# RWKV-7 recurrence on one core: the state steps of one chunk group move into the turn of the next group, and two groups are worked on per turn in matched order

## The chip, the cores and the metric

The kernel runs on 1 core of one Trainium2 chip. The metric is device time in microseconds (us) of one execution. The engines are named as in the profile: PE (TensorE, matmuls), PEld (its weight loads, which overlap PE), DVE (VectorE), ACT (ScalarE), POOL (GpSimd) and SP (SyncE, which here issues loads). Each engine works through its own instructions in order, and engines wait for each other on semaphores.

## What is computed

Four layers: RWKV-7, neighbourhood attention, S5, RWKV-7. The change is in the recurrence of the two RWKV-7 layers (the first and the fourth). It runs the same recurrence in two directions over 1,280 tokens (256 of context, 1,024 latent), for 16 heads of 64:

```python
def _rwkv7_step(state, inp):
    r, w, k, v, kk, a = inp
    sa = jnp.einsum("dbhvk,dbhk->dbhv", state, kk)
    state = (state * w[..., None, :] - sa[..., None] * (kk * a)[..., None, :]
             + v[..., None] * k[..., None, :])
    return state, jnp.einsum("dbhvk,dbhk->dbhv", state, r)
...
    _, y = lax.scan(_rwkv7_step, s0, (shared(r), to_scan(decay), to_scan(k_dir),
                                      shared(v), shared(kk), to_scan(iclr)))
    y = y[0] + _seg_flip(y[1], n_ctx, 1)
```

The backward direction reads the context reversed and then the latent tokens reversed. Afterwards each head's output is normalised (mean, variance), scaled, given a bonus term of r, k and v, and multiplied by a gate. All of it is float32.

## The kernel before

`rwkv_recur` takes the 1,024 channels as 8 tiles (`KT`) of 128 channels, two heads each. A tile's 1,280 tokens are 20 chunks of 64, and 5 groups of 4 chunks (256 tokens). A tile is done in two parts.

1. **Five turns** of `window` (L1946 to L2066 on PE, an inner loop at L2093, run 5 times from the same code). A turn turns one group into chunk maps, for both directions: score products, an inverse by repeated squaring (the `product` calls, L1892), and from it `TT` (state to state), `KHs` (what a chunk adds to the state), `QT` (what a query reads of the state) and the chunk's own outputs. The maps of a group are finished in the next turn (`transitions` and `local_outputs` on PE, `carried` and `queries` on DVE, `outputs` on ACT). All maps of all five groups are kept.
2. **The stretch between turns** (L2130 to L2193 on PE). Here the 20 state steps run for both directions: `step(n)` is two small matmuls per direction for the new state (L2106), two for the outputs it gives (L2119), and a DVE instruction per direction (L2720) that the next step waits for. Between the steps PE does the finishing of this tile's outputs (`head_sums` L1864, `widened` L1869, `token_sums` L390) and the preparation of the next tile (`lora` L1860). `add_forward` and `add_backward` (L2728, L2736) add the outputs of the states to `y`.

Both directions of one turn belong to the same tokens. The order of work on each engine is the order in which it is written; there is no scheduler. DVE, ACT and POOL have their code written out for all eight tiles. PE has two nested loops: over tiles (L2089), and over the turns of a tile (L2093). In a turn, an fp32 `matmul` call appears in the trace as two weight loads and two matmuls, a transpose as one of each. The turn's 422 calls, 14 of them transposes, are so 830 matmuls and 830 weight loads (the x counts of the rows below), and with its waits, counters and the branch 1,685 PE instructions. The stretch between turns has 1,354. `PROJECT_FILL` puts 96 empty semaphore instructions into PE's code ahead of the fourth layer's recurrence.

Of the kernel before, what the change touches and what calls it, by code (L numbers as in the profile page):

```python
# [1563 lines left out]
PROJECT_FILL = (0, 96)  # L1564


def rwkv_project(nc, k, j, dd, hid, mod_layer):
# [20 lines left out]
    with Phase(nc) as es:  # L1588
# [143 lines left out]
STEPS_BACK = [c for s in ((0, NCTX // C), (NCTX // C, NCH)) for c in reversed(range(*s))]  # L1732


def rwkv_recur(nc, k, j, o):
# [3 lines left out]
    y, t1, t2, y2, V2, G2 = (take(T) for _ in range(6))  # L1739
    w2t, par = take(4, P), take(NPAR)  # L1740
    TT, KHs, QT, pc = take(NW2, M), take(NW2, M), take(NW2, M), take(NW2, 8)
    tmp = t1[:, 0:4 * W2].rearrange("p (a b) -> p a b", b=W2)
    tmq = t2[:, 0:4 * W2].rearrange("p (a b) -> p a b", b=W2)
    ops, raw, v_win = take(4, 2, W2), take(3, 2, W2), take(W2)
    Vt, KB, RH = take(2, P), take(2, 4 * P), take(8, P)
    rk_post = k.arena.tensor[:, k.arena.at:k.arena.at + 2 * T]
    A0, A1, B1, Ya, Yb = (take(M) for _ in range(5))
    wide_post = k.arena.tensor[:, k.arena.at:k.arena.at + T]
    NT, M1, BF = take(M), take(M), take(2, M)
    B0, F = BF[:, 0, :], BF[:, 1, :]  # L1750
    gate_post = k.arena.tensor[:, k.arena.at:k.arena.at + T]
    M3, M4, _ = take(M), take(M), take(T - 2 * M)
# [4 lines left out]
    r2, k2 = rk_post[:, 0:T], rk_post[:, T:2 * T]  # L1757
# [9 lines left out]
    BESIDE = [6, 6, 6, 6, 5, 7, 7, 4, 5, 5, 7, 7]  # L1767
    AHEAD = [6, 4, 5, 0, 1, 2, 3, 6, 4, 4, 5, 5]
    KK_BANK, MEAN_BANK, BONUS_BANK, SCALE_BANK = (6, 4, 5), (4, 5, 4), (6, 4, 5), (6, 4, 5)
    KK_AHEAD, MEAN_LAST, BONUS_LAST, SCALE_LAST = (0, 1, 2), (0, 1, 2), (3, 4, 5), (0, 1, 2)  # L1770
    OUT_BANK = (7, 3, 2, 3, 7)

    def lora_bank(banks, i):
        which, s, c = PIECES[i]
        a, b = CHUNKS[c]
        at = W2 * s if c == 2 else 0
        return bank[banks[i]][:, at:at + b - a]
# [16 lines left out]

    with Phase(nc) as es:
# [6 lines left out]
        y_copied, mean_mm, mean_ev, post_sq, var_mm, var_ev, post_root, post_small, post_wide, scale_mm = (sem(n) for n in  # L1802
            ("y_copied", "mean_mm", "mean_ev", "post_sq", "var_mm", "var_ev", "post_root", "post_small", "post_wide", "scale_mm"))
        bonus_in, bonus_mm, bonus_ev, gate_sig, gated, scale_ev, post_done = (sem("bonus_in"), sem("bonus_mm"), sem("bonus_ev"),
            sem("gate_sig"), sem("gated", 1), sem("scale_ev", 3), sem("post_done"))
# [3 lines left out]
         f4_mm, z4_mm, f5_mm, gh_mm, tt_mm, yq_mm) = (sem(n + "_mm") for n in  # L1809
            ("x", "xt", "x2", "x2t", "x4", "f1", "m", "f2", "m4", "kv", "di", "kb", "z", "zt", "w", "z2", "z2t",  # L1810
             "f4", "z4", "f5", "gh", "tt", "yq"))
# [4 lines left out]
        f0_flip, f3_mm, f0_ready, y2_ready, yzt_ready, m3_summed = sem("f0_flip"), sem("f3_mm"), sem("f0_ready"), sem("y2_ready"), sem("yzt_ready"), sem("m3_summed", 1)  # L1816
        gh_ev, gh1_ev, zeroed = sem("gh_ev", 1), sem("gh1_ev", 1), sem("zeroed")
        s_mm, s_ev = ([sem(f"{n}{d}") for d in range(2)] for n in ("s_mm", "s_ev"))
        y_mm, y_ev = sem("y_mm"), sem("y_ev", 2)
# [3 lines left out]
        def _(sp):  # L1823
# [6 lines left out]
            def post_loads(dsts, first, e, off, seen):  # L1830
                for n, dst_ in enumerate(dsts):
                    sp.dma_start(dst_, dram_tile(k.proj, e + ((first + n) * KT + off))).then_inc(seen, 16)

            def turn(e, before, after):
                sp.wait_ge(post_done, e + 1)
                post_loads((V2, G2), 2, e, before, post_vg_in)
                sp.wait_ge(rk_used, e + 1)
                sp.wait_ge(v_used, e + 1)
                tile_loads(e, after)
                sp.wait_ge(f5_mm, e * NW2 + NW2)  # L1840
                post_loads((r2, k2), 0, e, before, post_rk_in)
# [3 lines left out]
            turn(0, 0, 1)  # L1845
            with sp.Fori(1, KT - 1) as e:
                turn(e, -1, 1)
            turn(KT - 1, -1, 0)
            sp.wait_ge(post_done, KT + 1)
            post_loads((V2, G2), 2, KT - 1, 0, post_vg_in)  # L1850
            sp.wait_ge(scale_mm, 3 * KT)
            post_loads((r2, k2), 0, KT - 1, 0, post_rk_in)
# [3 lines left out]
        def _(pe):  # L1856
            def lora(banks, i):
                which, s, c = PIECES[i]
                a, b = CHUNKS[c]
                PE.matmul(lora_bank(banks, i), w2t[:, 2 * which + s, :], hid[:, which, a:b], start=True, stop=True).then_inc(lora_mm, 1)  # L1860
# [11 lines left out]
            def scores(out, l, r, cross=0):  # L1872

                for d in range(2):
                    for g in range(2):
                        for hh in range(2):
                            for c in range(2):
                                at = (2 * g + c) * C
                                last = PE.matmul(part_of(out, c ^ (hh & cross), hh, g, d), ops[HP[hh], l, d, at:at + C],  # L1879
                                                 ops[HP[hh], r, d, at:at + C], start=True, stop=True)  # L1880
                return last

            def product(out, l, r, t, stay=0):


                for d in range(2):
                    for g in range(2):
                        for hh in range(2):
                            for c in range(2):
                                src, dst = c ^ (hh & t), c ^ (hh & (t + 1 + stay))  # L1890
# [13 lines left out]
            def transfers():  # L1904
# [4 lines left out]

            def gains(some):  # L1910
                for g, d, q in some:
                    for c, cp, hh, hp in tiles:
                        PE.matmul(bank[4 + c][hp, (4 + q) * C:(5 + q) * C], kt(cp, q, hp), Vt[cp, g, hp], start=True, stop=False)
# [3 lines left out]
                return last  # L1917

            def transitions():
                transfers()  # L1920
                gains(pairs).then_inc(tt_mm, 1)

            def local_outputs():
                for g in range(2):
                    for c, cp, hh, hp in tiles:
                        PE.matmul(bank[2 + c][hp, g * C:(g + 1) * C], Vt[cp, g, hp], part(M3, c, hh, g, 0), start=True, stop=False)
                    for d in range(2):
                        for c, cp, hh, hp in tiles:
                            PE.matmul(bank[2 + c][hp, g * C:(g + 1) * C], RH[cp, hh * 4 + g * 2 + d, C:2 * C],
                                      part(M4, c, hh, g, d), start=False, stop=(d == 1))  # L1930
                for g, d, q in pairs:
                    for c, cp, hh, hp in tiles:
                        last = PE.matmul(bank[2 + c][hp, (2 + q) * C:(3 + q) * C], RH[cp, hh * 4 + q, 0:C],
                                         part(M4, c, hh, g, d), start=True, stop=True)
                last.then_inc(yq_mm, 1)

# [6 lines left out]
            def window(it, late, scored):  # L1943
# [7 lines left out]
                pe.wait_ge(gh1_ev, it + 1)  # L1951
# [4 lines left out]
                pe.wait_ge(x2t_ev, it + 1)  # L1956
                hold(k, pe)
                product(low[0], B1, B0, 1).then_inc(x4_mm, 1)

                pe.wait_ge(nt_ev, it + 1)  # L1960
                pe.wait_ge(m3_summed, it + 1)
                hold(k, pe)
# [1025 lines left out]
```

## Time and profile before

| | us |
|---|---|
| median of 3 runs | 6585.77 (6576.9 to 6588.91) |
| the profiled execution | 6586.94 |
| its span, first to last instruction | 6585.1 |
| one turn of a tile, but the first | 19.31 |
| the first turn of a tile | 28.35 |
| last turn's end to the next tile's first product | 48.05 |

PE is busy for 5664.8 us of the span (86%), DVE for 45%, ACT for 31% and POOL for 29%. A row of a stretch gives, for each engine, its busy time in us and in brackets the number of its instructions, then the granted share of TensorE's clock (1.00 is 2.4 GHz, 0.50 is 1.2 GHz), the busy share of the DMA engines and GB/s. A row of the timeline gives start, duration, engine, source line, operation and shape, the count of merged instructions, and in square brackets how long the engine was idle before it and what ended that; "issue" is idle time in which it waited for nothing that the profile shows.

### The profile page before, as it was taken

The page shows a single profiled execution, that of the slowest core. Times are in us where ns is not written, and L with a number is a line of the kernel's source. Part 1 is how long each engine was busy: PE and PEld are TensorE (multiplying, and loading weights), DVE is VectorE, ACT ScalarE, POOL GpSimd, SP SyncE. Part 2 cuts the span into 40 slices and gives each one's busy share as a digit, 9 for nine tenths or more (in the row PEclk, how much of TensorE's full clock was granted, in tenths as well). Part 3 has the DMA queues.
Part 4 walks back from the last instruction along what each step waited for, and adds up shares of the span by engine and source line. Part 5 has one row for each costly group of instructions (what it writes and reads, how often), then busy time and mean ns, then how long its engine had stood idle before and what let it go on. Part 6 is the DMA issues. An engine that isn't in the chain of part 4 may idle for free. (4 is left out here: it accounts for less than half of the span.)

```text
span 6585.1 us, 214206 instructions
## 1 busy us (share of the span) xinstructions
PE 5664.8 (86%) x92672; PEld 3800.7 (58%) x92672; DVE 2987.2 (45%) x6387; ACT 2064.0 (31%) x3451; POOL 1881.3 (29%) x2006
## 2 busy tenths in 40 slices
PE   5999788888887899977888885698999788888887
PEld 4555577777774455445554553544454577777773
DVE  7100366666663233145534367522300466666661
ACT  3000245454451311133422132311100354544440
POOL 4452144444441335100002631000000344444440
PEclk9999999999998999988899998899999899999998
DMA  3222100001112222122212237522111001100002
GB/s 128 102 91 82 46 31 31 31 31 35 41 39 76 106 94 78 49 85 62 66 47 92 95 96 95 128 72 85 65 65 74 35 31 44 36 35 31 31 31 93
DMA packets 192661, 425.81 MB, mean 65 GB/s; under 512 B 24385, under 2 KB 108225, under 8 KB 192193
## 3 DMA queue, kind: packets, MB, share of 16 engines
q1 hardware_dynamic: 157440, 322.85, 16.4%
q10 hardware_dynamic: 34752, 96.51, 3.7%
q8 instruction: 318, 5.21, 0.3%
q14 instruction: 151, 1.23, 0.1%
HBM read 313.41 MB, written 105.87 MB: 64 GB/s over the span
## 5 line engine op out<-in xcount | busy, mean ns | idle before, releaser
L382 PE MATMUL ps<-arena 128*128 128x512 f32 x4544 | 1683.7, 532 | 60.2 <-ACT arena L336 18.4
L382 PEld LDWEIGHTS ps<-arena 128*128 128x128 f32 x4544 | 862.2, 190 | 877.4 <-issue 808.9
L1892 PE MATMUL ps<-arena 64*64 64x64 f32 x35840 | 735.8, 225 | 173.1 <-issue 76.4
L158 POOL TENSOR_TENSOR arena<-arena 128x512 f32<-128x512 f32 (+1 forms) x360 | 338.9, 958 | 1697.1 <-DMA arena<-w_mod 1686.9
L1892 PEld LDWEIGHTS ps<-arena 64*64 64x64 f32 x35840 | 642.5, 137 | 246.7 <-issue 232.2
L2297 ACT COPY arena<-ps 128x512 f32<-128x512 f32 (+1 forms) x880 | 536.3, 626 | 415.8 <-PE ps L1892 407.6
L2442 POOL TENSOR_TENSOR arena<-arena 128x256 f32<-128x256 f32 (+1 forms) x320 | 316.4, 996 | 813.2 <-DVE arena L2683 530.4
L540 PE MATMUL ps<-arena 128*128 128x512 f32 (+1 forms) x1152 | 422.9, 527 | 18.3 <-ACT arena L336 18.3
L2367 POOL MEMSET arena<- 128x1280 f32 (+4 forms) x22 | 15.1, 741 | 1330.8 <-POOLq L88 1330.8
L161 POOL TENSOR_TENSOR arena<-arena 128x256 f32<-128x256 f32 (+2 forms) x504 | 377.9, 762 | 51.2 <-issue 0.2
L1703 ACT COPY arena<-ps 128x1280 f32<-128x1280 f32 (+1 forms) x64 | 75.1, 1173 | 964.1 <-PE ps L382 749.0
L1625 DVE SCALAR_TENSOR_TENSOR arena<-arena 128x1280 f32<-128x1280 f32 (+1 forms) x80 | 118.1, 1549 | 555.6 <-PE ps L382 477.1
L2559 DVE TENSOR_TENSOR arena<-ps,arena 128x512 f32<-128x512 f32 x486 | 319.1, 686 | 88.7 <-PE ps L1879 43.3
L540 PEld LDWEIGHTS ps<-arena 128*128 128x128 f32 x1152 | 219.8, 191 | 211.2 <-issue 200.0
L1686 PE MATMUL ps<-arena 128*128 128x512 f32 (+1 forms) x640 | 259.3, 567 | 66.4 <-DVE arena L1647 66.4
L466 DVE SCALAR_TENSOR_TENSOR arena<-ps,arena 128x1024 f32<-128x1024 f32 (+1 forms) x56 | 50.5, 937 | 481.5 <-PE ps L382 481.5
L1860 PE MATMUL ps<-arena 128*128 128x512 f32 (+1 forms) x432 | 225.1, 626 | 43.1 <-DMA arena<-rw_par 36.8
L629 DVE RECIPROCAL arena<-arena 128x1280 f32<-128x1280 f32 x16 | 130.5, 8153 | 275.0 <-ACT arena L589 275.0
L2630 DVE TENSOR_TENSOR arena<-ps,arena 128x512 f32<-128x512 f32 x240 | 165.4, 689 | 173.6 <-ACT arena L2297 105.3
L2720 DVE SCALAR_TENSOR_TENSOR arena<-ps,arena 128x64 f32<-128x64 f32 x576 | 135.7, 277 | 230.5 <-PE ps L2106 220.4
L1686 PEld LDWEIGHTS ps<-arena 128*128 128x128 f32 x640 | 124.0, 195 | 200.4 <-issue 182.8
L1879 PE MATMUL ps<-arena 64*64 64x64 f32 x8832 | 193.0, 223 | 38.3 <-DVE arena L2630 15.0
(267 smaller groups left out, 9763.8 us busy)
## 6 DMA issues: line engine op xcount, KB each, us to landing
arena<-proj SPq DMA_DIRECT2D x158, 640.0 KB, 5.1
proj<-arena ACTq DMA_DIRECT2D x80, 640.0 KB, 3.8
arena<-w_mod SPq DMA_DIRECT2D x96, 512.0 KB, 7.5
arena<-rw_w SPq DMA_DIRECT2D x68, 512.0 KB, 3.4
xres<-arena ACTq DMA_DIRECT2D x24, 640.0 KB, 6.1
arena<-na_w_in SPq DMA_DIRECT2D x24, 512.0 KB, 3.6
arena<-x SPq DMA_DIRECT2D x16, 640.0 KB, 6.4
arena<-xres SPq DMA_DIRECT2D x16, 640.0 KB, 6.1
```

Of the source, the lines that this page charges most:

```text
L158: self.nc.gpsimd.tensor_tensor(out, strip[:, c:c + n, :], self.k.cond[:, c:c + n, s:s + 1].to_broadcast([P, n, P]), ALU.mult)
L161: self.nc.gpsimd.tensor_tensor(out, a, b, ALU.add)
L382: last = nc.tensor.matmul(k.ps[:, 3 * u + n, 0:b - a], w[:, c * P:(c + 1) * P], src[:, c, a:b], start=(c == 0), stop=(c == KT - 1))
L540: last = PE.matmul(k.ps[:, 3 * (s % 2) + n, 0:b - a], strips_[:, s % 2, c * P:(c + 1) * P], h[:, c, a:b], start=(c == 0), stop=(c == KT - 1))
L1686: last = nc.tensor.matmul(k.ps[:, 3 * u + m, 0:b - a], strips_[:, u, c * P:(c + 1) * P], xs[0][:, c, a:b], start=(c == 0), stop=(c == KT - 1))
L1860: PE.matmul(lora_bank(banks, i), w2t[:, 2 * which + s, :], hid[:, which, a:b], start=True, stop=True).then_inc(lora_mm, 1)
L1879: last = PE.matmul(part_of(out, c ^ (hh & cross), hh, g, d), ops[HP[hh], l, d, at:at + C], ops[HP[hh], r, d, at:at + C], start=True, stop= ...
L1892: last = PE.matmul(part_of(out, dst, hh, g, d), part(l, src, hh, g, d), rhs, start=True, stop=True)
L2297: SC.copy(out, in_).then_inc(ev, 1)
L2442: return GP_.tensor_tensor(eighths(out), eighths(in_), k.eye2.unsqueeze(1).to_broadcast([P, out.shape[1] // C, C]), ALU.add)
L2559: return V.tensor_tensor(out.rearrange("p (h g q) -> p h g q", h=2, g=2), in_.rearrange("p h (g q) -> p h g q", g=2), flat(mask).unsqueeze ...
L2630: return V.tensor_tensor(out.rearrange("p (h q c) -> p h q c", h=2, c=C), in_.rearrange("p h (q c) -> p h q c", c=C), k.eye2.unsqueeze(1). ...
```

## The change

The step loop leaves the stretch between turns. In a turn, PE, DVE and ACT now also run the four state steps of the group before (`step(0)` to `step(3)`, 8 matmul calls a step, 32 a turn), for both directions, and the two directions of a turn are different groups: forward group n beside backward group 0, 4, 3, 2, 1. So only one group's maps are kept (`TT`, `KHs`, `QT`, `Rk`). Outputs are added to `y` where the group is touched first, and through `yt` and POOL (`second_outputs`) where it is touched again.

With it come: `local_outputs` kept apart by direction (32 calls instead of 24 for the values), 4 instead of 2 transposes of `v`, two negations moved from DVE to ACT (`zt`, and the second half of `RH`), the transposes of `v` and `kk` moved behind the last step and `f3`, the product `w` moved behind the next group's first scores, and the finishing of a tile spread: the outputs of tile e-2 are normalised at the head of tile e. Between tiles PE has only the finishing and the preparation, no step and no chunk map. After the eighth tile there are now two tiles to finish, and none to prepare.

```diff
-PROJECT_FILL = (0, 96)
...
-            for _ in range(PROJECT_FILL[j]):
-                hold(k, pe)
...
-STEPS_BACK = [c for s in ((0, NCTX // C), (NCTX // C, NCH)) for c in reversed(range(*s))]
+BACK = (0, 4, 3, 2, 1)
+
+
+LOOP_FILL = (61, 52)
...
-    TT, KHs, QT, pc = take(NW2, M), take(NW2, M), take(NW2, M), take(NW2, 8)
+    TT, KHs, QT, Rk, pc = take(M), take(M), take(M), take(M), take(NW2, 8)
...
+            def step(n):
+                for d in range(2):
+                    at, col = map_of(d, n) * C, chunk_of(d, n) * C
+                    for hp in HP:
+                        PE.matmul(state_reads(d)[hp, col:col + C], Sst[hp, n % 2, d, :], QT[hp, at:at + C], start=True, stop=True)
+                    for hp in HP:
+                        last = PE.matmul(state_sums(d)[hp, :], TT[hp, at:at + C], Sst[hp, n % 2, d, :], start=True, stop=True)
+                    last.then_inc(s_mm[d], 1)
...
+            for _ in range(LOOP_FILL[j]):
+                PE.matmul(bank[7][HP[0], 0:C], k.ident[HP[0], 0:C], k.ident[HP[0], 0:C], start=True, stop=True)
...
+            def state_outputs(unit):
+                for d in range(2):
+                    at = outputs_to(d, unit)
+                    V.tensor_tensor(at, at, state_reads(d), ALU.add)
+                dve.drain().then_inc(y_ev, 1)
...
+            def second_outputs(unit, it):
+                pool.wait_ge(y_ev, it + 1)
+                hold(k, pool)
+                for d in range(2):
+                    if not first_touch(d, unit):
+                        at = y[:, cols((unit, BACK[unit])[d])]
+                        GP_.tensor_tensor(at, at, yt[:, d, :], ALU.add)
+                pool.drain().then_inc(y_sum, 1)
```

Three places in the order of the instructions. Where a semaphore's number is used again in another phase, the program prints the name it has there: `mod_w_in23,mod_w_in22` stand for `s_ev` of the two directions, `mod_w_in21` for `y_ev`, `mod_p_weighed` and `mod_v_weighed` for `s_mm`.

PE in a turn before, from the product `f2` to the products `z2t` and `z2`:

```order
L1892 MATMUL ps<-arena 64x64 [waits rw_y4_ev,rw_f1_ev]
L1892 MATMUL ps<-arena 64x64 x15
L1879 MATMUL ps<-arena 64x64 [waits rw_q_ev,rw_yw_ev]
L1879 MATMUL ps<-arena 64x64 x15
L1993 MATMUL ps<-arena 128x128 [waits rw_v_kept]
L1995 MATMUL ps<-arena 128x128 x2
L1993 MATMUL ps<-arena 128x128
L1995 MATMUL ps<-arena 128x128 x2
L1892 MATMUL ps<-arena 64x64 [waits rw_f2_ev]
L1892 MATMUL ps<-arena 64x64 x15
```

The same place on PE after the change (L1919 is the product, L1906 the scores, L1965 and L1967 a step's reads and sums):

```order
L1919 MATMUL ps<-arena 64x64 [waits rw_y4_ev,rw_f1_ev]
L1919 MATMUL ps<-arena 64x64 x15
L1965 MATMUL ps<-arena 64x64 [waits rw_yw_ev,rw_q_ev]
L1965 MATMUL ps<-arena 64x64
L1967 MATMUL ps<-arena 64x64 x2
L1965 MATMUL ps<-arena 64x64 x2
L1967 MATMUL ps<-arena 64x64 x2
L1906 MATMUL ps<-arena 64x64 x16
L1919 MATMUL ps<-arena 64x64 [waits rw_f2_ev]
L1919 MATMUL ps<-arena 64x64 x15
```

The transposes are gone from here and a step stands in their place. They now stand after the fourth step, on PE:

```order
L1967 MATMUL ps<-arena 64x64 x2
L1919 MATMUL ps<-arena 64x64 [waits rw_yzt_ready,rw_kb_ev]
L1919 MATMUL ps<-arena 64x64 x15
L2068 REGISTER_ALU
L2072 MATMUL ps<-arena 128x128 [waits rw_v_kept,mod_w_in21]
L2073 MATMUL ps<-arena 128x128
```

There they wait for `y_ev`, which DVE gives after the last step's state and both additions of outputs. On DVE before, from the third mask to the addition for `z2t`:

```order
L2559 TENSOR_TENSOR arena<-ps,arena 128x512 [waits rw_m4_mm]
L2509 SCALAR_TENSOR_TENSOR arena<-arena 128x256 [waits rw_decays]
L2510 SCALAR_TENSOR_TENSOR arena<-arena 128x256
L2540 TENSOR_TENSOR arena<-arena 128x512 [waits rw_kv_mm,rw_r_kept,rw_kb_mm,rw_decays,rw_betas_ready]
L2683 TENSOR_SCALAR arena<-ps 128x512 [waits rw_zt_mm]
L2543 TENSOR_TENSOR arena<-arena 128x512
L2630 TENSOR_TENSOR arena<-ps,arena 128x512 [waits rw_z2t_ev]
```

and on DVE after the change:

```order
L2551 TENSOR_TENSOR arena<-ps,arena 128x512 [waits rw_m4_mm]
L2636 SCALAR_TENSOR_TENSOR arena<-ps,arena 128x64 [waits mod_p_weighed]
L2636 SCALAR_TENSOR_TENSOR arena<-ps,arena 128x64 [waits mod_v_weighed]
L2506 SCALAR_TENSOR_TENSOR arena<-arena 128x256 [waits rw_decays]
L2507 SCALAR_TENSOR_TENSOR arena<-arena 128x256
L2636 SCALAR_TENSOR_TENSOR arena<-ps,arena 128x64 [waits mod_p_weighed]
L2636 SCALAR_TENSOR_TENSOR arena<-ps,arena 128x64 [waits mod_v_weighed]
L2529 TENSOR_TENSOR arena<-arena 128x512 [waits rw_r_kept,rw_kb_mm,rw_decays,rw_betas_ready]
L2636 SCALAR_TENSOR_TENSOR arena<-ps,arena 128x64 [waits mod_p_weighed]
L2636 SCALAR_TENSOR_TENSOR arena<-ps,arena 128x64 [waits mod_v_weighed]
L2647 TENSOR_TENSOR arena<-arena,ps 128x256 x2
L2608 TENSOR_TENSOR arena<-ps,arena 128x512 [waits rw_z2t_ev]
```

The step's state instructions (L2636) and the additions (L2647) came in, the negation of `zt` (L2683) went, and the `kk` operand (L2543 before) moved behind the addition for `z2t`. PE's turn now has 464 calls, 16 of them transposes: 912 matmuls and as many weight loads, and 1,854 instructions in all. The stretch between turns shrinks from 1,354 instructions to 342.

## Rows read from the trace of the kernel before

**Rows 1.** The page, its first line of engines: busy us, share, instructions.

```profile
PE 5664.8 (86%) x92672; PEld 3800.7 (58%) x92672; DVE 2987.2 (45%) x6387; ACT 2064.0 (31%) x3451; POOL 1881.3 (29%) x2006
```

**Rows 2.** Stretches: a first turn, a later turn, between tiles, the first layer's start, the end.

```profile
938.00:966.35 28.35, 20.86 (x830) 19.21 (x831) 19.60 (x28) 11.61 (x21) 12.74 (x14) 0.91 0.15 51
985.76:1005.07 19.31, 17.98 (x836) 16.71 (x837) 14.33 (x25) 11.70 (x22) 10.76 (x12) 1.00 0.00 0
1043.39:1091.44 48.05, 40.02 (x635) 27.22 (x633) 29.08 (x77) 17.81 (x26) 17.65 (x11) 0.91 0.06 20
...
759.00:783.00 24.00, 16.05 (x129) 10.49 (x132) 10.51 (x17) 14.89 (x22) 7.51 (x7) 0.78 0.00 1
...
6375.00:6464.00 89.00, 56.81 (x676) 38.18 (x674) 44.46 (x100) 24.17 (x31) 28.35 (x16) 0.72 0.10 40
```

**Rows 3.** PE in a later turn: the turn's last matmuls, transposes, products, product w.

```profile
983.83 1.98 PE L2061 MATMUL ps<-arena 64*64 64x128 f32 x32 [0.32 <-ACT arena L2297]
...
994.09 1.09 PE L2006 MATMUL ps<-arena 128*128 128x128 f32 x8
995.11 1.16 PE L1892 MATMUL ps<-arena 64*64 64x64 f32 x64
996.10 1.10 PE L2023 MATMUL ps<-arena 64*64 64x64 f32 x32
997.13 1.16 PE L1892 MATMUL ps<-arena 64*64 64x64 f32 x64
998.74 1.16 PE L1892 MATMUL ps<-arena 64*64 64x64 f32 x64 [0.44 <-POOL arena L2442]
```

**Rows 4.** PE between tiles: a state step among other work, and the sums over tokens.

```profile
1043.39 2.42 PE L390 MATMUL ps<-arena 128*128 128x2 f32 x20
...
1061.87 1.13 PE L1860 MATMUL ps<-arena 128*128 128x512 f32 x2
1062.93 0.45 PE L2106 MATMUL ps<-arena 64*64 64x64 f32 x8
1063.21 0.40 PE L2119 MATMUL ps<-arena 64*64 64x64 f32 x8
1063.54 0.66 PE L1869 MATMUL ps<-arena 128*128 128x128 f32 x4
```

**Rows 5.** DVE and ACT: a step's two state instructions, an addition of outputs, a negation.

```profile
1065.13 0.47 DVE L2720 SCALAR_TENSOR_TENSOR arena<-ps,arena 128x64 f32<-128x64 f32 x2
...
1066.12 0.41 DVE L2728 TENSOR_TENSOR arena<-arena,ps 128x256 f32<-128x256 f32 x1
...
985.85 0.60 ACT L2339 ACTIVATE arena<-ps 128x512 f32<-128x512 f32 x1 [2.16 <-PE ps L2061]
```

**Rows 6.** PE in a tile's first turn: its idle times of over 1 us.

```profile
938.00 1.99 PE L1892 MATMUL ps<-arena 64*64 64x64 f32 x64 [4.34 <-DVE arena L2559]
...
947.70 1.10 PE L1978 MATMUL ps<-arena 64*64 64x128 f32 x32 [1.99 <-DVEq L2660]
...
954.62 1.08 PE L1892 MATMUL ps<-arena 64*64 64x64 f32 x57 [2.13 <-issue]
...
958.49 1.14 PE L1892 MATMUL ps<-arena 64*64 64x64 f32 x59 [1.16 <-issue]
```

**Rows 7.** DMA packets that carry instructions, 938 to 966 us, a first turn.

```profile
q8 instruction: 7, 0.11, 1.6%
```

**Rows 8.** All DMA queues, 966 to 1043 us, the four later turns of that tile.

```profile
q1 hardware_dynamic: 782, 2.55, 9.3%
q14 instruction: 2, 0.02, 0.1%
```

**Rows 9.** 2987 to 3123 us, one turn of the attention layer's PE loop: instruction packets.

```profile
q8 instruction: 15, 0.25, 0.7%
```

**Rows 10.** The same turn as a stretch, and PE's first matmuls behind that loop's branch.

```profile
2986.83:3123.53 136.70, 109.50 (x1488) 72.07 (x1488) 75.78 (x304) 54.22 (x113) 0.00 (x0) 0.87 0.22 61
...
3123.74 2.79 PE L706 MATMUL ps<-arena 64*64 64x512 f32 x11 [3.51 <-issue]
```

More of the change, by code:

```diff
@@ L1870, in widened, with scores @@
                 last.then_inc(done, 1)
-            def scores(out, l, r, cross=0):
+            def scores(out, l, r):
                 for d in range(2):
@@ L1916, in gains @@
                                          RH[cp, hh * 4 + q, C:2 * C], start=False, stop=True)
[L1917 to L1921, printed above, removed]
+                last.then_inc(tt_mm, 1)
             def local_outputs():
[L1924 to L1930, printed above, removed]
@@ L1931, in local_outputs @@
                 for g, d, q in pairs:
                     for c, cp, hh, hp in tiles:
-                        last = PE.matmul(bank[2 + c][hp, (2 + q) * C:(3 + q) * C], RH[cp, hh * 4 + q, 0:C],
+                        PE.matmul(bank[2 + c][hp, (d * 2 + g) * C:(d * 2 + g + 1) * C], vt(cp, g, d, hp), part(M3, c, hh, g, d),
+                                  start=True, stop=False)
+                    for c, cp, hh, hp in tiles:
+                        PE.matmul(bank[2 + c][hp, (d * 2 + g) * C:(d * 2 + g + 1) * C], RH[cp, hh * 4 + q, C:2 * C],
+                                  part(M4, c, hh, g, d), start=False, stop=True)
@@ L2161, in _ @@
-                lora(BESIDE, 4)
-                step(6)
-                pe.wait_ge(*y_seen(0))
-                lora(BESIDE, 5)
-                step(7)
+                head_sums(MEAN_BANK, 2, y2, mean_mm)
+                pe.wait_ge(norm_wide, e + 1)
+                widened(KK_BANK, 0, t2, kk_mm)
+                lora_seen(1)
+                widened(KK_BANK, 1, t2, kk_mm)
+                lora_seen(2)
+                widened(KK_BANK, 2, t2, kk_mm)
+                pe.wait_ge(bonus_in, e + 1)
@@ L2280, in _, with keep_y, outputs @@
-            for i in range(4):
-                lora_sigmoid(0, AHEAD, i)
-            kk_root(0)
-            for i in range(4, 12):
-                lora_sigmoid(0, AHEAD, i)
-            decay(0, 0)
+            def keep_y(p):
+                act.wait_ge(post_sum, p + 1)
+                act.wait_ge(y_sum, min(p, KT) * NW2 + 1)
+                SC.copy(y2, y)
+                act.drain().then_inc(y_copied, 1)
+            def outputs(unit, it):
+                act.wait_ge(yq_mm, it)
+                if unit not in (1, 2) and it > 1:
+                    act.wait_ge(y_sum, it - 1)
+                for d in range(2):
+                    last = SC.copy(outputs_to(d, unit).rearrange("p (g c t) -> p c g t", g=2, t=C),
+                                   pair[1][:, :, 2 * d * C:2 * (d + 1) * C].rearrange("p c (g t) -> p c g t", t=C))
+                last.then_inc(yw_ev, 1)
@@ L2338, in window @@
                     act.wait_ge(gh_mm, it)
-                    SC.mul(flat(RH[:, 0:4, :]), bank[4], -1.0).then_inc(gh_ev, 1)
+                    for half in range(2):
+                        last = SC.mul(flat(RH[:, 4 * half:4 * half + 4, :]), bank[4 + half], -1.0)
+                    last.then_inc(gh_ev, 1)
+                kk_root(e)
+                for i in range(4):
+                    lora_sigmoid(e, i)
+                post_square(e)
+                if e:
+                    act.wait_ge(ops_ready, e * NW2)
@@ L2673, in window @@
                     masked(M3, high[2], k.m_i).then_inc(m3_ev, 1)
+                    step(late, it, 0)
                     dve.wait_ge(m4_mm, it)
@@ L2793, in _ @@
-                mask_rest()
-                operands_keys(e + 1, 0)
-                sums(e + 1, 1)
+            it = KT * NW2 + 1
+            carried(NW2 - 1, it)
+            for c in range(3):
+                centred(KT, MEAN_BEFORE, c)
+            queries(it)
+            for n in range(4):
+                step(NW2 - 1, it, n)
+            state_outputs(NW2 - 1)
+            for c in range(3):
+                bonus(KT, BONUS_BEFORE, c)
+            variance(KT, VAR_BEFORE)
+            post_inverse(KT)
```

867 lines of the change are left out of this document (390 added, 477 removed).

## The prediction

> **What bounds the kernel now.** I read the page first and then the stretches of one tile of the recurrence. PE is busy for 86% of the span [rows 1], and in a later turn for 17.98 of 19.31 us, with DVE at 14.33, ACT at 11.70 and POOL at 10.76 [rows 2]. So a turn is PE's, and what is added to PE there is paid in full. Between two tiles PE is busy for 40.02 of 48.05 us and in a tile's first turn for 20.86 of 28.35 [rows 2]. The idle time of a tile is in these two, some 15 us, and 9.6 us of it stand in four gaps [rows 6]. A tile takes 28.35 + 4 x 19.31 less 0.2 (its last turn) + 48.05 = 153.5 us; there are 16 tiles. The change adds to the part where PE is full and takes away where it is not.
>
> **Steps inside the turns.** Between tiles a step costs PE 0.28 us for its 8 sum matmuls (1062.93 to 1063.21) and 0.33 for its 8 read matmuls (to 1063.54), 0.61 together [rows 4]. Four of them in a turn are 2.44 us. The local outputs have 8 calls more, 16 matmuls; 64 product matmuls take 0.99 us (995.11 to 996.10) [rows 3], so 0.25. Two transposes more at 1.02 / 8 (994.09 to 995.11) [rows 3] are 0.26. PE gets 2.95 us more work in each of 80 turns.
>
> **Waits inside a turn.** I followed one turn through the four engines with these durations, a hand-over of 0.1 to 0.2 us. These idle times of PE are new or longer:
> - Both negations of `RH` are on ACT; the second ends 0.5 us later than DVE's did (a negation takes 0.60 [rows 5]). Behind the two products PE waits 0.4, and ACT's later copies are late by as much, 0.35.
> - The copies of local outputs, now two, stand ahead of the copy of `f1`: 0.2.
> - `z2t` waits for ACT's negation of `zt`, which DVE did before beside that of `z`, and `w` (1.03 us, 996.10 to 997.13 [rows 3]) no longer fills this; the step there does in part: 0.4.
> - The transposes wait for `y_ev`: behind the last step come a hand-over, two state instructions (0.47), two additions at 0.41 [rows 5] with their drain and a hand-over, 1.6 us, of which `f3` (0.49) covers a third: 1.1.
> - Behind them DVE does the `kk` operand and then the addition that the first scores wait for, both late because DVE waits for the same transposes: 0.9, where it was 0.3.
> - The last maps wait for ACT, which has the copy of `w` ahead of that of `f5`: 0.5 instead of 0.3.
>
> Together 3.8 us of idle time where the same count gave 2.25 before (0.44 and 0.32 of it in [rows 3]): 1.6 more. A later turn grows by 2.95 + 1.6 = 4.5, to 23.8 us. The last turn of a tile has no next operands and saves 0.7 of this: 23.1. DVE gets per turn 4 x 0.47 + 2 x 0.37 less two negations of 0.6 each, so 15.7 of 23.8 us: not the bound. ACT's three additions (two negations, a copy, a wider copy of `v`) make some 13.4. The 1,280-wide finishing instructions of DVE stand behind the second step of turns 0 and 1 and delay the third state by about 1 us there, which the transposes and products ahead of that step cover; without that cover it would be 1 us in each of 32 turns.
>
> **The first turn.** Today it takes 9.05 us more than a later one. The half clock at its start (mean 0.91 [rows 2]) is about 2.5 of this, DVE's two finishing instructions about 1.5, and 2.13 + 1.16 of it are "issue" gaps [rows 6] at places where the program waits for nothing; the other small ones bring these to 4 to 5. Rows 7 and 8 say what they are: 7 packets of instructions are loaded during this turn and none on the same queue in the four later ones. The code of the turn stays and is loaded anew for each tile. After the change the finishing is gone from this place, and PE comes out of wide matmuls at full clock; the code loads stay. I take 4.5 instead of 9.05: 28.3 us, with 1 and 9 as its ends.
>
> **Between tiles.** What stays for PE is 2 x 2.3 for the sums over tokens (1043.39 to the next matmul), eight `lora` at 1.06 and four of half width, 2 x 2.7 for `head_sums`, 2 x 1.5 for `widened` at 0.59 per 4 [rows 4], and 1.2 for the first scores: 24.9 us. The branch back to the tile's head needs code that is gone: 3.6 us, as in the attention loop (3.51 [rows 10]). The half clock costs about 2.5 on the first `lora`s as today, the last masks on DVE 1.3, and the chain mean, square, sums, root, spread 1. That makes 33.3 instead of 48.05. The chain itself, with ACT's four table loads, needs about 28, so PE's own order decides; ends are 28 and 38.
>
> **Start and end of a layer.** From the first tile's data to its first product it is now 23.3 of the 24 us of its stretch, in which ACT is busy for 14.89 [rows 2]. The same preparation, now with an idle round of finishing, takes 30.9. After the last turn a layer now needs 88.9 of the 89 us of the last stretch [rows 2], in which it also prepares a ninth tile for nothing. Afterwards: the last maps and four bare steps (16), one finishing (17) and a second one that depends on it by `y2` (25): 58.
>
> **The sum per layer.** Eight tiles x (-0.05 + 3 x 4.5 + 3.8) = +138. Seven stretches between x (33.3 - 48.05) = -103. Start +7.6, end -31. Sum +11.6, for two layers +23. The profiled execution took 6586.94, as good as the median of 6585.77: 6610 us. The loads of a tile have a turn of 19 us or more to land in and are hidden as before. The addition in POOL (`second_outputs`) has the rest of the turn.
>
> **Rivals.**
> A, **the turn's code no longer stays** (slower). The old turn has 1,685 instructions in 7 packets [rows 7], so about 250 in one. With one packet loaded ahead 8 packets are kept over the branch, and none is loaded again [rows 8]. The new turn has 1,854 instructions and so lies on 8 packets at least; with the one ahead it is 9. The attention loop (1,488 matmuls a turn [rows 10]) loads 15 packets in every turn [rows 9]. The limit is between 8 and 14, and 9 is next to the largest number seen to stay. If it is 8, each of the 4 x 16 branches back costs 3.5 us of idle time [rows 10], and the loads during the turn, priced by the gaps of 2.13 and 1.16 and their smaller kin less the waits they swallow, another 3.5: 64 x 7 = +448, 7058 us. It decides as soon as one packet too few stays. For it speaks the nearness, against it only that no row shows the limit. The Trainium skill (Runtime: NRT & Kernel Launch, Instruction fetch mechanics) says that PE's instruction memory holds 128 KiB, 2048 instructions, as a FIFO filled in blocks of 256, with the next block fetched ahead. By its count alone 1,854 fit; by its fetching ahead the ninth block pushes out the first. The trace agrees with blocks of about 250 and shows nothing of the limit.
>
> B, **PE's idle time goes** (faster). If the limit is so wide that the whole tile loop stays (1,854 + 342 instructions, 9 or 10 packets), the first turn is like the others (-4 x 16) and the 3.6 us at the tile's head vanish together with a part of the half clock (-4.3 x 14): 6486. The same would come of hand-overs that cost a turn 1.5 us less than I count (80 x 1.5 = 120).
>
> C, **the four steps are a chain that shows**: if DVE's queue keeps each state back until PE waits for it (operands and scans stand between), each turn gains another 1 us: 6690. The gaps before steps in my walk are nil, since products of 0.97 us stand between them; this is inside my range.
>
> **How the numbers follow.** The forecast, 6610, has 0.42. Its own range is 6490 to 6740: a turn may grow by 3 (work alone) to 6 us, 80 times, and the stretch between tiles may be 28 to 38 us, 14 times, and these seldom go together. A has 0.36 and 6950 to 7150, B 0.17 and 6440 to 6540, and 0.05 is left for other waits. So the range that holds 8 in 10 must reach from B into A: 6460 to 7110. A measurement can tell about 0.2% (13 us) from no change. Of the forecast's mass 0.35 is below 6573 and 0.10 within, so faster is 0.15 + 0.16 = 0.31, same 0.05, slower 0.23 + 0.36 + 0.05 = 0.64.
>
> **What would show it.** A later turn of 23.8 us with PE idle 1.1 us ahead of the transposes at L2072 and 0.9 ahead of the scores; 33 us from a turn's last maps to the next tile's first product; no packet on the instruction queue in turns 1 to 4. A shows as 8 or 9 packets in every turn, "issue" idle time of over 3 us at L1919 at its head, and turns of 30 us. B shows as no packets between tiles either. I am wrong altogether if a later turn stays under 22 us, because then my hand-overs are counted twice.

## The result, and the profile after

The changed kernel takes 7306.57 us in the median (7302.58 to 7325.49), against 6581.34 us before (6575.27 to 6588.91): a ratio of 1.1106 with an interval of 1.1092 to 1.112. It is 725 us slower; the forecast was 6610 and the range ended at 7110. Its profiled execution has a span of 7323.3 us, 738 more than the 6585.1 of before. The page after, its lines of engines and of instruction packets:

```profile
PE 5839.7 (80%) x92266; PEld 3987.1 (54%) x92266; DVE 2989.5 (41%) x6257; ACT 2213.3 (30%) x3695; POOL 1893.4 (26%) x2010
...
q8 instruction: 843, 13.81, 0.8%
```

PE's share has fallen from 86% [rows 1] to 80%, but PE is also busy for 175 us more. Now the stretches of the kernel after (columns as in [rows 2]: the stretch, its length, busy time of PE, weight loads, DVE, ACT and POOL with counts, granted clock, DMA share, GB/s). First the recurrences of layers 0 and 3 up to the last turn's branch, then what follows each up to the attention loop and to the end, then a stretch from a tile's last branch to the end of the next tile's first turn, and one later turn of each layer:

```profile
701.00:2418.02 1717.02, 1225.39 (x37980) 1050.13 (x37980) 797.25 (x1482) 694.52 (x1193) 555.68 (x551) 0.87 0.08 27
5541.54:7147.21 1605.67, 1162.94 (x37962) 994.05 (x37962) 814.28 (x1480) 694.23 (x1193) 548.67 (x551) 0.92 0.09 29
2418.02:2761.33 343.31, 292.20 (x1072) 158.19 (x1068) 101.67 (x97) 73.50 (x84) 73.72 (x82) 0.90 0.25 91
7147.21:7323.30 176.09, 143.99 (x619) 71.11 (x614) 33.82 (x47) 13.53 (x15) 16.44 (x10) 0.88 0.26 87
1177.15:1236.73 59.58, 47.19 (x1077) 36.19 (x1075) 35.74 (x62) 32.59 (x51) 23.50 (x21) 0.91 0.07 25
1068.55:1104.91 36.36, 26.46 (x917) 24.11 (x915) 16.30 (x31) 13.31 (x25) 14.06 (x12) 0.81 0.02 4
5695.10:5727.06 31.96, 23.77 (x918) 21.90 (x915) 18.01 (x33) 13.40 (x25) 13.58 (x12) 0.89 0.02 5
```

The first five of the kernel before, in the same order:

```profile
702.20:1966.94 1264.74, 1081.03 (x37840) 913.94 (x37840) 785.21 (x1486) 608.69 (x1055) 533.27 (x543) 0.95 0.10 34
5110.78:6373.87 1263.09, 1088.50 (x37840) 914.71 (x37840) 783.82 (x1484) 608.74 (x1055) 535.66 (x543) 0.95 0.10 34
1966.94:2340.76 373.82, 313.59 (x1406) 171.78 (x1402) 121.19 (x158) 84.38 (x101) 86.20 (x88) 0.90 0.24 87
6373.87:6585.10 211.23, 170.49 (x952) 88.33 (x948) 54.72 (x108) 24.39 (x32) 28.35 (x16) 0.86 0.23 78
1042.29:1118.93 76.64, 61.14 (x1467) 46.41 (x1465) 48.34 (x103) 29.78 (x47) 29.25 (x24) 0.91 0.10 37
```

The two recurrences are 452 and 343 us longer, the layers' ends 31 and 35 shorter, and 9 us are elsewhere. Inside a tile, the part that the change meant to shorten is shorter, 59.58 instead of 76.64 us. All of the loss is in the later turns (the second to the fifth of a tile). On the mean of the 32 in each layer, from branch to branch, they take 36.50 us in layer 0 and 33.34 in layer 3, against 19.23 and 19.24: +553 and +451 us over the 32 turns of each layer.

What a later turn does in these 36.36 us: the instruction packets of 1068.55 to 1104.91 us, PE's waits in it by line and releaser (us in total, times, longest), and the first two matmul groups behind the branch (start, length, and in brackets the idle time ahead).

```profile
q8 instruction: 9, 0.15, 1.8%
```

```profile
PE ps L1919 <- issue: 7.4, 5, 3.0
PE ps L1906 <- issue: 0.8, 1, 0.8
PE ps L1943 <- issue: 0.5, 1, 0.5
...
PE ps L1957 <- issue: 0.3, 1, 0.3
```

```profile
1072.68 0.69 PE L1919 MATMUL ps<-arena 64*64 64x64 f32 x31 [2.95 <-issue]
1075.72 1.22 PE L1919 MATMUL ps<-arena 64*64 64x64 f32 x33 [2.35 <-issue]
```

Nine packets in a turn that had none [rows 8], and nine in every one of the 64. This is rival A, down to the place: "issue" idle time of 3 us at L1919 at the turn's head. The second half of the price is in the column of the clock. Two groups of products in this turn, and the same two groups in turns without packets (the first in run e5, the second in run e7 below); the columns end in busy us and mean ns of one, then idle time:

```profile
L1919 PE MATMUL ps<-arena 64*64 64x64 f32 x448 | 11.4, 249 | 7.6 <-issue 7.4 <-POOL arena L2436 0.2
L1937 PE MATMUL ps<-arena 64*64 64x64 f32 x32 | 1.2, 312 | 0.0
```

```profile
L1919 PE MATMUL ps<-arena 64*64 64x64 f32 x448 | 9.0, 221 | 0.5 <-issue 0.3
L1937 PE MATMUL ps<-arena 64*64 64x64 f32 x32 | 0.7, 223 | 0.3 <-ACT arena L2324 0.3
```

PE stops eight times without anything that it waits for, 9.0 us in all, beside nine packets. The granted clock of the turn is 0.81 (a mixture of 2.4 and 1.2 GHz), and the same 448 matmuls take 11.4 us instead of 9.0.

### The profile page after: what moved, and what is told of

Read it like the earlier page. It is cut to its first block and busy times, and to the rows that moved or that the text cites. A ratio compares the mean times of both kernels' runs of the same rounds, so it can differ in the third digit from the quotient of the medians.

```text
span 7323.3 us, 212706 instructions
## 1 busy us (share of the span) xinstructions
PE 5839.7 (80%) x92266; PEld 3987.1 (54%) x92266; DVE 2989.5 (41%) x6257; ACT 2213.3 (30%) x3695; POOL 1893.4 (26%) x2010
## 5 line engine op out<-in xcount | busy, mean ns | idle before, releaser
L382 PE MATMUL ps<-arena 128*128 128x512 f32 x4544 | 1683.4, 532 | 61.9 <-ACT arena L336 18.4
L1919 PE MATMUL ps<-arena 64*64 64x64 f32 x35840 | 840.2, 234 | 482.5 <-issue 450.8
L1919 PEld LDWEIGHTS ps<-arena 64*64 64x64 f32 x35840 | 715.7, 145 | 580.9 <-issue 572.0
L540 PE MATMUL ps<-arena 128*128 128x512 f32 (+1 forms) x1152 | 422.7, 527 | 18.2 <-ACT arena L336 18.2
L2356 POOL MEMSET arena<- 128x1280 f32 (+5 forms) x30 | 19.3, 698 | 1331.1 <-POOLq L88 1331.1
L2551 DVE TENSOR_TENSOR arena<-ps,arena 128x512 f32<-128x512 f32 x480 | 313.9, 686 | 105.6 <-PE ps L1906 92.3
L1906 PE MATMUL ps<-arena 64*64 64x64 f32 x8704 | 218.7, 225 | 150.5 <-issue 102.0
L1681 PE MATMUL ps<-arena 128*128 128x512 f32 (+1 forms) x640 | 259.0, 566 | 66.1 <-DVE arena L1644 66.1
L2618 DVE TENSOR_TENSOR arena<-ps,arena 128x512 f32<-128x512 f32 x82 | 56.7, 692 | 582.5 <-PE ps L1943 578.4
L1906 PEld LDWEIGHTS ps<-arena 64*64 64x64 f32 x8704 | 179.1, 137 | 172.9 <-issue 172.9
L2636 DVE SCALAR_TENSOR_TENSOR arena<-ps,arena 128x64 f32<-128x64 f32 x624 | 157.6, 282 | 222.0 <-PE ps L1967 218.2
```

The lines of the kernel that those rows point to most:

```text
L382: last = nc.tensor.matmul(k.ps[:, 3 * u + n, 0:b - a], w[:, c * P:(c + 1) * P], src[:, c, a:b], start=(c == 0), stop=(c == KT - 1))
L540: last = PE.matmul(k.ps[:, 3 * (s % 2) + n, 0:b - a], strips_[:, s % 2, c * P:(c + 1) * P], h[:, c, a:b], start=(c == 0), stop=(c == KT - 1))
L1681: last = nc.tensor.matmul(k.ps[:, 3 * u + m, 0:b - a], strips_[:, u, c * P:(c + 1) * P], xs[0][:, c, a:b], start=(c == 0), stop=(c == KT - 1))
L1906: last = PE.matmul(part_of(out, c, hh, g, d), ops[HP[hh], l, d, at:at + C], ops[HP[hh], r, d, at:at + C], start=True, stop=True)
L1919: last = PE.matmul(part_of(out, dst, hh, g, d), part(l, src, hh, g, d), rhs, start=True, stop=True)
L2551: return V.tensor_tensor(out.rearrange("p (h g q) -> p h g q", h=2, g=2), in_.rearrange("p h (g q) -> p h g q", g=2), flat(mask).unsqueeze ...
```

## The experiments

The theory: a turn of PE's loop keeps its code only if the packets that it touches, and the one loaded ahead, are no more than eight. The rival: the turn is long through its own work, the steps' chain and the waits. The code of a turn can be moved against the packets without touching it, by a fill that stands once per layer ahead of the loops: `PROJECT_FILL` counts empty semaphore instructions, `LOOP_FILL` products whose result nobody reads, four instructions each, and the two numbers are those of layers 0 and 3. Where a turn starts in a packet is read from the "issue" gaps, which stand 256 instructions apart.

**e1, the kernel before, 8 empty instructions more in one layer.**

```
-PROJECT_FILL = (0, 96)
+PROJECT_FILL = (8, 88)
```

> The kernel before with 8 empty PE instructions more ahead of the recurrence of layer 0 (they stand once per layer, far outside its loops), and 8 fewer ahead of that of layer 3. PE's work is the same to 0.5 us. Where the loads of instruction packets stall PE in the trace of before, the loop of a turn (1,685 instructions) starts at 106 of 256 in its first packet in layer 0, so it ends at 1,791 of 1,792 and lies on 7 packets; 8 more push its end onto an eighth, and with the one loaded ahead it is 9. In layer 3 it starts at 79 and stays there. Theory A (a loop whose code touches 8 packets no longer stays): in layer 0 every turn loads 9 packets and takes 28 to 32 us instead of 19.3, so 32 later turns cost 300 to 400 us and the whole 6,900 to 7,000 us; layer 3 keeps turns of 19.3 us without a packet. Rival (the turn of the changed kernel is long through its own work and waits: the steps, the states' chain, the clock): nothing changes in either layer, 6,585 us, 19.3 us a turn, because no work is added.

Measured: 6798.47 us, ratio 1.0325 (1.0304 to 1.0345), 213 us slower by 8 instructions that do nothing. Layer 3, beside it as a control, kept 19.24 us a turn. But layer 0 did not load in each turn: alternately one takes 18.4 us and the next 31 to 34. Two turns in a row, and the packets of the second:

```profile
992.50:1010.94 18.44, 17.10 (x815) 15.79 (x816) 13.64 (x24) 11.69 (x22) 10.76 (x12) 1.00 0.00 0
1010.94:1042.83 31.89, 23.36 (x851) 21.32 (x848) 14.87 (x26) 11.89 (x22) 10.62 (x12) 0.84 0.02 5
```

```profile
q8 instruction: 9, 0.15, 2.4%
```

In the first there is no packet on this queue, and it is shorter than the 19.3 us of the kernel before. That 8 empty instructions bring the packets and the long turns is as the theory has it; that only every second turn loads is not. Its price, 300 to 400 us, was for every turn.

**e2, e3 and e4, the changed turn shortened: on seven packets, on eight, and the kernel before shortened alike.** All three leave out the second term of the gains and of the local outputs. The diff is that of e2; e3 has the fill (43, 87), and e4 is the kernel before without the same two terms:

```
-                    for c, cp, hh, hp in tiles:
-                        last = PE.matmul(bank[4 + c][hp, (4 + q) * C:(5 + q) * C], bt(cp, q, hp),
-                                         RH[cp, hh * 4 + q, C:2 * C], start=False, stop=True)
...
-                        PE.matmul(bank[2 + c][hp, (d * 2 + g) * C:(d * 2 + g + 1) * C], RH[cp, hh * 4 + q, C:2 * C],
-                                  part(M4, c, hh, g, d), start=False, stop=True)
...
-LOOP_FILL = (61, 52)
+LOOP_FILL = (17, 87)
```

> The changed kernel with 32 of its 448 products a turn left out (the second term of the gains, from RH, and that of the local outputs, from M4), so that a turn has 1,726 instructions, and with the fill ahead of its loops set so that the turn starts at 16 of 256 in a packet in both layers: it lies on 7 packets. The outputs therefore lack these terms. Theory A: no packets in turns 1 to 4, a later turn of 22 to 24 us (23.8 forecast for the whole turn, less 32 x 4 instructions or some 1.0 us by the 0.99 us of 64 product matmuls), the whole 6,450 to 6,600 us. Rival (own work and waits): a later turn stays at 32 to 36 us, less 1.0 us, the whole about 7,220 us.

> The same instructions in a turn as in the run with 7 packets (32 products left out, 1,726 instructions), but the turn starts at 120 of 256 in both layers, by 26 more empty products once in layer 0 and none more in layer 3; it ends in an eighth packet. Theory A: 9 packets in every turn, turns of 30 to 34 us, the whole 7,050 to 7,250 us. Rival: the same time as with 7 packets to 10 us, whatever that is.

> The kernel before with the same two terms left out (32 products of a turn: 1,557 instructions, 7 packets). With the run of the changed kernel on 7 packets it gives what the rearrangement itself costs or brings once the code stays. By the prediction's sum without the code (+23 us) the changed one is within -100 and +160 us of this one. This one: 1.0 us off each of 80 turns and 16 stretches between at most, 6,480 to 6,510 us; a later turn of 18.3 us. If instead the added waits are twice what was counted (turns of 26 us), the changed one is 250 us slower than this one even with its code resident.

Measured: e2 6499.45 us, ratio 0.9868 (0.9852 to 0.9885); e3 6842.27 us, 1.0392 (1.0375 to 1.0409); e4 6553.07 us, 0.9957 (0.994 to 0.9973). A later turn of e2 and of e4:

```profile
985.06:1007.92 22.86, 19.34 (x853) 17.93 (x851) 17.03 (x30) 13.12 (x25) 13.48 (x12) 1.00 0.00 0
```

```profile
981.67:1000.51 18.84, 17.04 (x771) 15.71 (x769) 14.38 (x25) 11.68 (x22) 10.76 (x12) 1.00 0.00 0
```

e2 and e3 have the same instructions in a turn and differ by 343 us. e3 ends 54 instructions into its eighth packet and again loads in every second turn (23 and 31 to 36 us), so it is below the 7,050 expected. The rival falls: by it e2 should have taken 7,220.

e4 against e2 is the change with its code resident, but with 32 products of each turn left out on both sides: this shortened pair gains 54 us by it. A turn of e2 is 4.0 us longer (22.8 against 18.8 on the mean), but from a tile's last branch to the end of the next first turn it takes 57.4 us instead of 76.6. Per tile, 148.7 instead of 151.9 us.

**e5 and e6, all of the work, a shorter code.** The transfer (`RH` with the betas) and the queries' share (`RH` with `M4`) have the same stationary operand. One product over both, with a moving operand of two pieces, makes 16 calls fewer:

```
-                        PE.matmul(bank[4 + c][hp, q * C:(q + 1) * C], RH[cp, hh * 4 + q, 0:C], bt(cp, q, hp),
-                                  start=True, stop=True)
+                        last = PE.matmul(halves(bank[4 + c][hp, :])[:, :, q * C:(q + 1) * C], RH[cp, hh * 4 + q, 0:C],
+                                         bt_and_m4(cp, q, hh), start=True, stop=True)
+                last.then_inc(tt_mm, 1)
...
-                        last = PE.matmul(bank[2 + c][hp, (4 + q) * C:(5 + q) * C], RH[cp, hh * 4 + q, 0:C],
-                                         part(M4, c, hh, g, d), start=True, stop=True)
```

`M4` is moved in SBUF to stand behind `KB`. The gains take the place in `pair[1]` that the queries had, DVE reads transfer and queries first and the gains behind the copy of the outputs, and PE waits for `nt_ev` ahead of all three. The turn has 1,789 instructions. e5 and e6 differ only in the fill.

> The changed kernel with all of its computation, but with two products on the same stationary operand made one: the transfer of the state (RH with the betas) and the queries' share (RH with M4) go as one product of 2 x 64 columns, 16 calls a turn fewer. The turn has 1,789 instructions instead of 1,854, and the fill sets its start to 1 of 256 in a packet in both layers, so it ends at 1,790 of 1,792, on 7 packets. Theory A (what counts is how many packets the turn touches, with the one ahead not over 8): no packet in turns 1 to 4, a later turn of 22.8 (the run with 32 products left out) plus up to 0.5 us, whole kernel 6,500 to 6,560 us, under the kernel before by 0.4 to 1.3%. If the limit is another one (if it is 1,790 instructions too many, or the packet ahead counts once more) turns load 9 packets at least every second time and the whole is 6,830 to 7,200 us.

> The same merged turn of 1,789 instructions, but its start in a packet where the changed kernel has it: 192 of 256 in layer 0 (ends 189 into its eighth packet) and 51 in layer 3 (ends 48 into it). The work of a turn is that of the merged kernel. Theory A, as refined by the runs with 3 and 54 instructions in the eighth packet, which loaded in every second turn: layer 0 loads 9 packets in each turn and takes 35 to 37 us, layer 3 in every second one and takes 28 to 29 on the mean, the whole 7,050 to 7,200 us. Rival (the merging itself, less work and an earlier read of the queries, brings the time): 6,500 to 6,560 us as with 7 packets.

Measured: e5 6557.99 us, ratio 0.9964 (0.995 to 0.9978), 24 us faster than the kernel before and 749 than the changed one; e6 7060.99 us, 1.0728 (1.0707 to 1.0749). e5 loads no code packet in turns 1 to 4 (its page has 259 on this queue where the changed kernel has 843). e6 does what the refined theory said, layer by layer: 35.2 us and nine packets in each turn of layer 0, 23 and 31 to 36 alternately in layer 3. That is 503 us between two kernels with the same work. A later turn of e5, and its waits where the prediction had named them:

```profile
1001.40:1024.48 23.08, 20.30 (x885) 18.89 (x883) 16.84 (x30) 13.11 (x25) 13.48 (x12) 1.00 0.00 0
```

```profile
1003.84 1.10 PE L1941 MATMUL ps<-arena 64*64 64x128 f32 x32 [0.34 <-ACT arena L2326]
...
1017.19 0.33 PE L2072 MATMUL ps<-arena 128*128 128x128 f32 x1 [0.22 <-DVEq L2649]
...
1020.77 0.70 PE L1906 MATMUL ps<-arena 64*64 64x64 f32 x32 [1.40 <-DVE arena L2610]
...
1023.68 1.17 PE L2109 MATMUL ps<-arena 64*64 64x128 f32 x17 [0.35 <-ACT arena L2283]
```

**e7, e9 and e10, the changed turn itself, moved.** Only the fill differs: `LOOP_FILL` (13, 87) in e7, (26, 87) in e9, (19, 90) with two empty instructions more in layer 0 in e10.

> The changed kernel, its turn untouched (1,854 instructions), with the fill ahead of the loops set so that it starts at 0 of 256 in both layers (192 and 52 before): it ends 62 instructions into its eighth packet, the least that its length allows. If a turn that barely enters the eighth packet loads only every second time, as with 3 and 54 instructions in it: turns of 24 and 33 us by turns, mean 28.5, the whole 7,307 - 32 x 8.0 - 32 x 4.8 = 6,900 us. If each turn loads: 33 us in both layers, 7,200 us. If alignment is nothing: 7,307 us.

> The changed kernel, its turn untouched, with the fill ahead of the loop of layer 0 set so that the turn starts at 52 of 256 there too, as it already does in layer 3. If the 3.2 us by which a turn of layer 0 is longer than one of layer 3 (36.5 against 33.3) come of the start alone (192: the first packet holds 64 instructions of the turn, and the second is only asked for when they run): layer 0 takes 33.3 a turn, the whole 7,307 - 32 x 3.2 = 7,200 us. If they belong to the layer (its data, its neighbours): 7,307 us.

> The changed kernel, its turn untouched, started at 26 of 256 in layer 0 and at 38 in layer 3, so that it ends 88 and 100 instructions into its eighth packet. With 3, 48, 54 and 62 it loaded in every second turn, with 114 and more in each. It tells where one passes into the other. If what counts is that the branch back comes before the ninth packet is asked for, it lies between 62 and 114: a layer that loads in every second turn takes 29 us a turn on the mean, one that loads in each 33, so 6,950 us (both by turns), 7,080 (one), or 7,210 (none).

Measured: e7 6949.76 us, ratio 1.0559 (1.054 to 1.0578); e9 7208.93, 1.0941 (1.0909 to 1.0972); e10 7183.43, 1.0902 (1.0856 to 1.0948). e9 shows that the 3.2 us between the layers belong to the start at 192: at 52 layer 0 takes 33.5. Where a turn ends in the eighth packet decides how often it loads (start plus length less 1,792; for e1 that is 106 + 8 + 1,685 - 1,792 = 7, which the expectations of e6, e7 and e10 give as 3):

| instructions in the eighth packet | kernel | a later turn, mean us; which turns load |
|---|---|---|
| none | before, e2, e4, e5 | 19.2, 22.8, 18.8, 23.1 |
| 7 | e1 (layer 0) | 25.6, every second |
| 48, 54, 62 | e6 (layer 3), e3, e7 | 28.3, 28.3, 29.0, every second |
| 88, 100, 114 | e10 (layers 0 and 3), e9; after (layer 3) has 114 too | 33.0, 33.0, 33.5; 33.3, each |
| 189, 254 | e6, after (both layer 0) | 35.2, 36.5, each |

The end decides and not the start: layer 3 of e6 starts at 51 and loads in every second turn, e9 starts at 52 and loads in each. The two kinds of turn in e7, with all of the changed kernel's work, on the mean 23.7 and 34.2 us (the second shown is a tile's last turn, which carries the next tile's loads):

```profile
877.11:900.65 23.54, 20.49 (x919) 19.07 (x917) 16.32 (x29) 13.10 (x25) 13.13 (x12) 1.00 0.00 0
900.65:936.59 35.94, 25.27 (x916) 23.20 (x914) 11.08 (x25) 13.00 (x23) 5.68 (x8) 0.81 0.21 66
```

Of the 36.36 us of the turn shown of the kernel after, this one needs 23.54; of the 12.8 us of difference 6.0 are PE's longer busy time (26.46 against 20.49) and 6.9 its idle time. How near 23.5 is to a turn that never has a loading one beside it is known to less than 1 us only: such a turn is 0.4 us longer in e3 than in e2, and 0.8 shorter in e1 than in the kernel before.

**e8, the five turns written out for PE.**

```
-                with pe.Fori(0, NW2) as w:
+                for w in range(NW2):
                     window(e * NW2 + w, e * (NW2 + 1) + w)
```

> The changed kernel with the five turns of a tile written out one behind the other for PE alone (9,597 instructions instead of a loop of 1,854): same work, no branch back between turns, all of the code loaded in order. It tells the price of loading in order from that of branching back into a packet that is gone (3 us and then 2.6 us of PE's idle time at the head of a turn in layer 0). Theory A: 7.24 packets a turn at 3.9 to 4.1 us each, 28.5 to 30 us a turn in both layers, the whole 6,900 to 7,050 us. If loading in order is hidden, as the few small gaps of the first turns before suggested: 24 us a turn and 6,600 us.

Measured: 7021.41 us, ratio 1.0668 (1.0648 to 1.0687). A tile, and its code packets:

```profile
1123.52:1301.96 178.44, 135.09 (x4725) 115.63 (x4723) 100.55 (x184) 86.54 (x150) 66.96 (x67) 0.96 0.09 31
```

```profile
q8 instruction: 39, 0.64, 1.5%
```

With some 60 us for the stretch around the first turn, as in the kernel after, 118 are left for four turns, 29.6 us each. This is a short tile: by the count of its matmuls a later turn takes 29.9 us on the mean in layer 0 and 30.9 in layer 3. So code loaded in order costs 6 to 7 us a turn over a resident one, and the branch back into code that is gone the rest: 2 to 4 us with the start at 52 (33.3 and 33.5), 7 with it at 192 (36.5). In order it also keeps the clock: 0.96 over the tile.

## Why the prediction was wrong

The forecast failed at one step: **the turn's code stays**. It gave rival A 0.36 and the case without it 0.59. What it had in hand was better than that. Seven packets and none later [rows 7, 8] say that eight are enough for the old turn, and nine were never seen to stay. The runs show the limit at the lower end of the "between 8 and 14" that the rows left open: none loaded where seven are touched, nine loaded in each turn where the eighth is entered by 88 instructions or more. The rule that the prediction quoted from the Trainium skill (Runtime: NRT & Kernel Launch, Instruction fetch mechanics), 2048 instructions in blocks of 256 with the next one fetched ahead, is a limit of eight packets, and the runs agree with it; the prediction did not count it among what speaks for A. Two things neither the rows nor the rule said: that a loop with 7 to 62 instructions in the eighth packet loads in every second turn only, and that the old turn of layer 0 ended one instruction ahead of the edge (106 + 1,685 = 1,791), so that any addition to it at that start had to cross.

**The price of A was too low.** It was 7 us a turn: 3.5 for the branch and 3.5 for the rest. Measured are about 13 us in layer 0 and 10 in layer 3 over a resident turn of 23.5. The branch's gap was near (2.95 us). The 3.5 for the loads was taken from the idle gaps of a first turn [rows 6], where the half clock was counted as a cost of its own; in a turn that loads it is part of the price, 6.0 of 12.8 us. The start of the turn in its packet was not thought of: 64 instructions in the first packet cover nothing of the second's load, and a second gap of 2.35 us stands behind the first.

**The sum without the code was near, by what can be told.**
- Later turn: +4.5 us forecast. e2 over e4 gives +4.0, e5 with 16 calls fewer +3.9 over before. Of e5's 23.08 us PE is busy for 20.30, 2.3 more than before (2.95 forecast, for 16 calls more), and idle for 2.8, 1.4 more (1.6 forecast).
- The hand-overs, one by one, as e5's rows show them: behind the two products 0.34 (0.4 forecast), last maps 0.35 (0.5). The transposes wait for 0.22 where 1.1 was forecast, and the first scores for 1.40 where 0.9 was: DVE's delay is in the scores' wait, not twice. The prediction counted 3.8 us of idle time for the new turn and 2.25 for the old one; measured are 2.8 and 1.3. Both are about 1 us too high, and only their difference was right, by luck.
- First turn and the stretch between tiles: 28.3 + 33.3 = 61.6 us forecast against 76.4 before. On the mean of the 14 stretches the changed kernel takes 60.4 and e5 60.3 (28.5 and 31.8), with loading turns ahead and without. e2 takes 57.4 and e3, its turns loading, 57.0: a loading turn ahead makes no difference here, and why the shortened turn saves 3 us in this stretch is not shown.
- Layer's end: 31 us less forecast, 31 and 35 measured. Layer's start: 7.6 more forecast. Up to the first turn's branch it was 13 and 8 more, with that turn's own packets in it.
- Whole: +23 us forecast. The pair with the same terms left out says -54 (6499 against 6553), e5 with the merged product -24. For the whole change as it was written there is only an estimate, from the profiled executions of after, e7, e9 and e10 with e7's packet-free 23.7 us in the place of every later turn: 6,609, 6,615, 6,584 and 6,576 us, against 6,587 before. With a resident turn known to less than 1 us, 64 times, this can't tell a gain of 40 from a loss of 80, and +23 is inside it. Rival C did not come: a turn of e5 is 0.7 us shorter than forecast, not longer. Nor did B: nothing stays over a tile (10 packets between tiles).

e5 is faster than before by 24 us. How much of it is the merged product is not separated, and it may be all: in the kernel before the same merging was not tried.

## What to carry to other kernels

Count the instructions of a loop and see where they lie before adding to it. A turn that touches seven packets of 256 runs here at the speed of its work; one that reaches well into the eighth pays 10 to 13 us for 1,854 instructions, one that barely enters it some 5 on the mean of two turns, and a few empty instructions far outside the loop decide which it is. So an edit that lengthens such a loop must first buy its length, here by one product in the place of two with the same stationary operand, and the fill ahead must be set anew.

A change that loses 725 us may lose them to one limit that has nothing to do with its idea. Take the limit away (leave out a piece of work on both sides alike, which here left a gain of 54 us) before the idea is given up; what the shortened pair gains is not yet what the whole one would.

## What the runs showed of the hardware

- PE's code loads cost twice: idle time, 9.0 us beside nine packets, and a lower granted clock in the turn that holds these gaps (0.81 against 1.00; the same matmuls of L1937 at 312 ns beside 223).
- With 7 to 62 instructions in the eighth packet every second turn has no packet. In e1 the ninth is asked for right behind the branch that ends the turn without packets; the queue from 1010.94 to 1011.60 us:

```profile
q8 instruction: 1, 0.02, 13.0%
```

The loading turn that this begins asks for its last packet at 1040.41 us. From 1040.50 to 1044.00 us, over its closing branch, there is none, and the next turn finds all of its code. Why the one ahead isn't asked for there is not shown.
- The same loop of 1,854 instructions, started at 0 of a packet in both layers (e7) or at 192 and 52 (after), makes 357 us of difference, with not one instruction of it changed.
- In e4, whose turn touches seven packets, 13 of the 64 later turns have one packet. Where looked at, it starts 0.05 us behind the branch out of a tile's first turn, and the turn takes 18.91 us where the next takes 18.84: a packet on the queue need not stop PE.
